# Expert stage of a mixture-of-experts layer: the tokens' rows stationary, the gate and up weights moving

## The chip, the cores and the metric

One core of a Trainium2 chip runs the whole program. The metric is the device time of one execution in microseconds; the median of several executions is compared. TensorE (PE) multiplies: an operand of 128x128 is loaded and stays (stationary, a weight load), the other streams past it column by column (moving), and the result lands in PSUM, eight banks of 512 float32 a partition. ACT (ScalarE) and DVE (VectorE) read PSUM and write SBUF. SP (SyncE) and POOL (GpSimd) issue DMAs here.

## The reference

One layer of a hybrid encoder for 1024 prompt rows and 64 sample rows, model width 1024: three token mixers, then a mixture of experts, then a norm. The change lies in the experts: each row goes to 2 of 16 experts of inner width 256, all in float32.

```
hf = h.reshape(B * T, D)                        # D = 1024
... top group, top 2 experts in it -> combine (rows x 16)
for e in range(N_EXPERTS):                      # 16
    he = jax.nn.silu(hf @ p['w_exp_gate'][e]) * (hf @ p['w_exp_up'][e])     # D_FF_EXPERT = 256
    out = out + combine[:, e:e + 1] * (he @ p['w_exp_down'][e])
```

## The kernel before, in words

The routing stage sorts the chosen rows by expert and pads each expert to whole tiles of 128 rows, MT = 32 tiles in all. `owner_i` holds the expert of each tile, `row_token` the rows in it. `stage_experts` (from L2407) then runs over the 32 tiles, with two buffers (parity b) of everything:

- SP loads (`load`, L2436) the tile's gate and up weights into `w_in` and its down weights into `w_down`, 1 MB each. The load for tile t + 2 waits until tile t's gate and up matmuls are over (`gu_psum`), that of down until its down matmuls are (`down_psum`). In between it stores finished tiles (`store`, L2447) to `ys_dram`.
- POOL gathers the tile's rows with an indirect DMA into `x` (L2468), as soon as the turns of the tile two before are over.
- TensorE takes, in program order: `gate_up(t)` (L2482), `turn(t + 1)` (L2473), `down(t)` (L2493), and so on; the order is written out by hand, in a loop of two tiles. `turn` makes 8 transposes of 128x128, into two PSUM banks, so that the model dimension lies on the partitions (`xt`). `gate_up` has a block of the weights stationary and the 128 rows of `xt` moving: 4 x 8 matmuls of 128 columns. So gate and up come out with the inner dimension (256, as two blocks of 128) on the partitions. `down` has `hid` stationary and the down weights moving: 2 x 2 matmuls of 512 columns.
- ACT unloads the first half of the turned rows (`unload`, L2525), takes the silu of the gate half (`silu_of`, L2531) and unloads half of down's result (`store_half`, L2537). DVE unloads the other half of the turns (L2565), multiplies silu and up into `hid` (`hidden`, L2571), and unloads the other half of down's result (L2577). Both keep to the order hidden or silu (t), unload (t + 1), store_half (t).
- Each parity has a bank for gate and up (`ps[2 + b]`) and two for down (`ps[4 + 2 * b]`, `ps[5 + 2 * b]`).

After it, `stage_combine` gathers each row's two results and adds them.

Of the kernel before, what the change touches and what calls it, by code (L numbers as in the profile page):

```python
# [20 lines left out]
P = 128  # L21
# [2385 lines left out]
def stage_experts(nc, g, d):  # L2407


    with ExitStack() as ctx:  # L2410
# [3 lines left out]
        def sem(name):  # L2414
            return (g.kept if name in SOFTWARE_DMA else ctx).enter_context(nc.semaphore("ex_" + name))

        w_in = sb("w_in", [P, 2, 2, KD, FF])
        w_down = sb("w_down", [P, 2, FF // P, D])
        x = sb("x", [P, 2, D])
        xt = sb("xt", [P, 2, KD, P])  # L2420
        silu = sb("silu", [P, 2, 2 * P])
        hid = sb("hid", [P, 2, FF // P, P])
        y = sb("y", [P, 2, D])
        S = {n: sem(n) for n in "in_loaded0 in_loaded1 down_loaded0 down_loaded1 x_loaded0 x_loaded1 turned xt_out gu_psum silu hid down_psum y_out stored0 stored1".split()}
        pair = lambda name: (S[name + "0"], S[name + "1"])
        in_loaded, down_loaded, x_loaded, stored = pair("in_loaded"), pair("down_loaded"), pair("x_loaded"), pair("stored")
        ps = [ctx.enter_context(nc.psum_tensor(f"ex_ps{b}", [P, 512], F32)) for b in range(8)]
# [6 lines left out]
        @block.sync  # L2434
        def _(sp):
            def load(t, b, rounds):  # L2436

                if rounds is not None:
                    sp.wait_ge(S["gu_psum"], rounds)
                e = sp.value_load(g.owner_i[0:1, bass.ds(t, 1)], min_val=0, max_val=NE - 1)  # L2440
                sp.dma_start(w_in[:, b, 0], gate_view[:, bass.ds(e * KD, KD), :]).then_inc(in_loaded[b], 16)
                sp.dma_start(w_in[:, b, 1], up_view[:, bass.ds(e * KD, KD), :]).then_inc(in_loaded[b], 16)
                if rounds is not None:
                    sp.wait_ge(S["down_psum"], rounds * 2)
                sp.dma_start(w_down[:, b], down_view[:, bass.ds(e * (FF // P), FF // P), :]).then_inc(down_loaded[b], 16)

            def store(t, b, count):  # L2447
                sp.wait_ge(S["y_out"], count)
                sp.dma_start(ys_view[:, bass.ds(t, 1), :], y[:, b:b + 1]).then_inc(stored[b], 16)

            load(0, 0, None)
            load(1, 1, None)
            with sp.Fori(1, MT // 2) as r:
                for b in range(2):
                    load(r * 2 + b, b, r * 2 + (b - 1))

                    store(r * 2 + (b - 2), b, r * 4 + (2 * b - 2))
            for b in range(2):
                store(MT - 2 + b, b, 2 * MT - 2 + 2 * b)
            for b in range(2):  # L2460
                sp.wait_ge(stored[b], 8 * MT)

        @block.gpsimd
        def _(pool):
            for t in range(MT):
                if t >= 2:
                    pool.wait_ge(S["turned"], t - 1)
                nc.gpsimd.indirect_dma_start(x[:, t % 2], None, g.h2_dram,  # L2468
                                             bass.IndirectOffsetOnAxis(ap=g.row_token[:, t:t + 1], axis=0)).then_inc(x_loaded[t % 2], 16)

        @block.tensor
        def _(pe):
            def turn(t, b, rounds, freed):  # L2473

                pe.wait_ge(x_loaded[b], rounds)
                if freed is not None:
                    pe.wait_ge(S["xt_out"], freed)
                for k in range(KD):
                    last = nc.tensor.transpose(ps[k // 4][:, P * (k % 4):P * (k % 4) + P], x[:, b, P * k:P * k + P], g.ident[:])
                last.then_inc(S["turned"], 1)  # L2480

            def gate_up(t, b, rounds, freed):  # L2482
                pe.wait_ge(in_loaded[b], rounds)
                pe.wait_ge(S["xt_out"], t * 2 + 2)
                if freed is not None:
                    pe.wait_ge(S["hid"], freed)
                for m in range(4):
                    for k in range(KD):
                        last = nc.tensor.matmul(ps[2 + b][:, P * m:P * m + P], w_in[:, b, m // 2, k, P * (m % 2):P * (m % 2) + P], xt[:, b, k],  # L2489
                                                start=m == 0 and k == 0, stop=m == 3 and k == KD - 1, skip_group_check=True)  # L2490
                last.then_inc(S["gu_psum"], 1)

            def down(t, b, rounds, freed):  # L2493
                pe.wait_ge(down_loaded[b], rounds)
                pe.wait_ge(S["hid"], t + 1)
                if freed is not None:
                    pe.wait_ge(S["y_out"], freed)
                for c in range(2):
                    for k in range(FF // P):
                        last = nc.tensor.matmul(ps[4 + 2 * b + c][:], hid[:, b, k], w_down[:, b, k, 512 * c:512 * c + 512],  # L2500
                                                start=k == 0, stop=k == FF // P - 1)
                    last.then_inc(S["down_psum"], 1)

            turn(0, 0, 16, None)
            gate_up(0, 0, 32, None)
            turn(1, 1, 16, 2)
            down(0, 0, 16, None)
            gate_up(1, 1, 32, None)
            turn(2, 0, 32, 4)
            down(1, 1, 16, None)  # L2510
            with pe.Fori(1, MT // 2 - 1) as r:
                for b in range(2):
                    gate_up(r * 2 + b, b, r * 32 + 32, r * 2 + (b - 1))
                    turn(r * 2 + (b + 1), 1 - b, r * 16 + (16 + 16 * b), r * 4 + (2 * b + 2))
                    down(r * 2 + b, b, r * 16 + 16, r * 4 + (2 * b - 2))
            t = MT - 2
            gate_up(t, 0, 16 * MT, t - 1)
            turn(t + 1, 1, 8 * MT, 2 * t + 2)
            down(t, 0, 8 * MT, 2 * t - 2)
            gate_up(t + 1, 1, 16 * MT, t)  # L2520
            down(t + 1, 1, 8 * MT, 2 * t)

        @block.scalar
        def _(act):
            def unload(t, b, freed):  # L2525
                act.wait_ge(S["turned"], t + 1)
                if freed is not None:
                    act.wait_ge(S["gu_psum"], freed)
                nc.scalar.activation(xt[:, b, 0:4], ps[0][:].rearrange("p (k t) -> p k t", k=4), ACT.Copy).then_inc(S["xt_out"], 1)

            def silu_of(t, b, freed):  # L2531
                act.wait_ge(S["gu_psum"], t + 1)
                if freed is not None:
                    act.wait_ge(S["hid"], freed)
                nc.scalar.activation(silu[:, b], ps[2 + b][:, 0:2 * P], ACT.Silu).then_inc(S["silu"], 1)  # L2535

            def store_half(t, b, freed):  # L2537
                act.wait_ge(S["down_psum"], t * 2 + 1)
                if freed is not None:
                    act.wait_ge(stored[b], freed)  # L2540
                nc.scalar.activation(y[:, b, 0:512], ps[4 + 2 * b][:], ACT.Copy).then_inc(S["y_out"], 1)

            act.preload_act_table(ACT.Silu)
            unload(0, 0, None)
# [18 lines left out]
        @block.vector  # L2563
        def _(dve):
            def unload(t, b, freed):  # L2565
                dve.wait_ge(S["turned"], t + 1)
                if freed is not None:
                    dve.wait_ge(S["gu_psum"], freed)
                nc.vector.tensor_copy(xt[:, b, 4:8], ps[1][:].rearrange("p (k t) -> p k t", k=4)).then_inc(S["xt_out"], 1)

            def hidden(t, b, freed):  # L2571
                dve.wait_ge(S["silu"], t + 1)
                if freed is not None:
                    dve.wait_ge(S["down_psum"], freed)
                nc.vector.tensor_tensor(hid[:, b].rearrange("p k t -> p (k t)"), silu[:, b], ps[2 + b][:, 2 * P:], ALU.mult).then_inc(S["hid"], 1)  # L2575

            def store_half(t, b, freed):  # L2577
                dve.wait_ge(S["down_psum"], t * 2 + 2)
                if freed is not None:
                    dve.wait_ge(stored[b], freed)  # L2580
                nc.vector.tensor_copy(y[:, b, 512:], ps[5 + 2 * b][:]).then_inc(S["y_out"], 1)

            unload(0, 0, None)
            hidden(0, 0, None)
            unload(1, 1, None)
            store_half(0, 0, None)
            hidden(1, 1, None)
            unload(2, 0, 1)
            store_half(1, 1, None)
            with dve.Fori(1, MT // 2 - 1) as r:  # L2590
                for b in range(2):
                    hidden(r * 2 + b, b, r * 4 + (2 * b - 2))
                    unload(r * 2 + (b + 1), 1 - b, r * 2 + b)
                    store_half(r * 2 + b, b, r * 16)
            t = MT - 2
            hidden(t, 0, 2 * t - 2)
            unload(t + 1, 1, t)
            store_half(t, 0, 8 * t)
            hidden(t + 1, 1, 2 * t)
            store_half(t + 1, 1, 8 * t)  # L2600


# [241 lines left out]
```

## Time and profile before

| | us |
|---|---|
| median of 3 runs | 2373.51 (2373.3 to 2375.67) |
| the profiled execution | 2377.59 |
| its span | 2375.5 |
| expert stage, starts of its first turn and of its last down matmul | 1914.8, 2301.0 |
| mean granted clock of TensorE over the span | 0.941 |

Times in the profile are microseconds from the start of the span, unless they are marked ns. PE is TensorE's matmuls, PEld its weight loads, SPq and POOLq the sequencers that issue DMAs. `out<-in` names tiles by the program's names; for a matmul the moving operand stands before the stationary one. A granted clock of 1.00 is 2.4 GHz, 0.50 is 1.2 GHz.

### The profile page before, as it was taken

The numbers are of one execution on the slowest core, as the hardware profiler recorded it, in microseconds if no ns is written. First come the engines' busy times: TensorE is split into PE (matmuls) and PEld (weight loads), VectorE is DVE, ScalarE is ACT, GpSimd is POOL, SyncE is SP. The second block draws the span as 40 slices with busy tenths as digits, with TensorE's granted clock in tenths as the row PEclk, the third lists the DMA queues.
The fourth block names the chain that finished last, engine by engine and source line by source line (L and its number), as shares of the span: only waits on it lengthen the run. The fifth ranks groups of instructions, "written<-read, shape, count | busy, mean of one in ns | idle before, by whom it ended". The sixth has DMA issues, their size and how long they took to land. (4 is left out here: it accounts for less than half of the span.)

```text
span 2375.5 us, 26287 instructions
## 1 busy us (share of the span) xinstructions
PE 2087.1 (88%) x10411; PEld 1413.2 (59%) x10411; DVE 707.9 (30%) x1540; ACT 399.3 (17%) x850; POOL 187.9 (8%) x226
## 2 busy tenths in 40 slices
PE   6998599899969997996599999699699589999976
PEld 3663365544446654654498888466344368888852
DVE  3747503102061111332244544211133511111117
ACT  4120110022040001222122121300011111111102
POOL 2000000000000001200121221000100000000015
PEclk8999799999989998997799999899799789999998
DMA  8085320310010102115500000101420089999975
GB/s 271 28 164 182 123 73 1 75 36 0 0 32 27 40 13 37 36 36 1 19 10 10 1 1 10 45 27 40 156 80 36 14 302 355 349 355 352 353 249 198
DMA packets 196860, 245.70 MB, mean 103 GB/s; under 512 B 34759, under 2 KB 164247, under 8 KB 194679
## 3 DMA queue, kind: packets, MB, share of 16 engines
q1 hardware_dynamic: 188184, 214.51, 31.2%
q0 software_dynamic: 8592, 30.01, 3.4%
q8 instruction: 61, 1.00, 0.2%
q14 instruction: 23, 0.19, 0.0%
HBM read 212.28 MB, written 31.04 MB: 102 GB/s over the span
## 5 line engine op out<-in xcount | busy, mean ns | idle before, releaser
L2489 PEld LDWEIGHTS ex_ps<-ex_xt,ex_w_in 128*128 128x128 f32 x2048 | 235.0, 193 | 18.0 <-issue 14.8
L2489 PE MATMUL ex_ps<-ex_xt,ex_w_in 128*128 128x128 f32 x2048 | 235.3, 276 | 2.8 <-DMA ex_w_in<-in_w_exp_up 2.8
L1474 PE MATMUL cv_ps<-h,cv_w 128*128 128x364 f32 (+1 forms) x576 | 181.0, 477 | 16.5 <-DMA cv_w<-in_w_in 16.5
L1474 PEld LDWEIGHTS cv_ps<-h,cv_w 128*128 128x128 f32 x576 | 111.3, 194 | 85.4 <-DMA cv_w<-in_w_in 17.1
L2134 PE MATMUL pj_ps<-pj_w_out,mix 128*128 128x512 f32 (+1 forms) x288 | 127.2, 601 | 23.3 <-DMA pj_w_out<-in_w_out 23.3
L940 PE MATMUL b_gate_ps<-h,b_merge_w 128*128 128x364 f32 (+1 forms) x384 | 123.1, 474 | 7.5 <-DMA b_merge_w<-in_w_br_b 7.5
L940 PE MATMUL a_gate_ps<-h,a_merge_w 128*128 128x364 f32 (+1 forms) x384 | 122.6, 473 | 6.8 <-DMA a_merge_w<-in_w_br_a 6.8
L2500 PE MATMUL ex_ps<-ex_w_down,ex_hid 128*128 128x512 f32 x256 | 118.2, 604 | 6.4 <-DVE ex_hid L2575 4.3
L459 PE MATMUL fr_ps<-h,fr_w_gate 128*128 128x364 f32 (+1 forms) x384 | 121.8, 476 | 0.0
L2134 PEld LDWEIGHTS pj_ps<-pj_w_out,mix 128*128 128x128 f32 (+1 forms) x288 | 53.2, 187 | 92.1 <-issue 68.2
L940 PEld LDWEIGHTS b_gate_ps<-h,b_merge_w 128*128 128x128 f32 x384 | 74.0, 193 | 52.5 <-DMA b_merge_w<-in_w_br_b 7.7
L940 PEld LDWEIGHTS a_gate_ps<-h,a_merge_w 128*128 128x128 f32 x384 | 73.7, 192 | 51.5 <-DMA a_merge_w<-in_w_br_a 6.9
L459 PEld LDWEIGHTS fr_ps<-h,fr_w_gate 128*128 128x128 f32 x384 | 72.8, 192 | 51.0 <-issue 10.3
L2500 PEld LDWEIGHTS ex_ps<-ex_w_down,ex_hid 128*128 128x128 f32 x256 | 46.0, 189 | 59.7 <-issue 55.6
L2575 DVE TENSOR_TENSOR ex_hid<-ex_silu,ex_ps 128x256 f32<-128x256 f32 x32 | 13.5, 421 | 225.4 <-ACT ex_silu L2535 225.4
L1862 PE MATMUL gd_ps<-gd_w_gate,h 128*128 128x128 f32 x576 | 70.0, 275 | 0.0
L1228 PE MATMUL gla_ps<-h,branch 128*128 128x364 f32 (+1 forms) x192 | 60.3, 477 | 7.9 <-DMA branch<-in_w_in 7.9
L1862 PEld LDWEIGHTS gd_ps<-gd_w_gate,h 128*128 128x128 f32 x576 | 67.1, 192 | 0.0
L1228 PE MATMUL gla_ps<-w_va,h 128*128 128x512 f32 x144 | 64.9, 613 | 0.0
L428 PE MATMUL fr_ps<-h,branch 128*128 128x360 f32 (+1 forms) x192 | 61.0, 482 | 3.1 <-ACT h L573 3.1
L946 PE MATMUL a_br_ps<-branch,a_merge_w 128*128 128x364 f32 (+1 forms) x192 | 62.4, 468 | 0.0
L946 PE MATMUL b_br_ps<-branch,b_merge_w 128*128 128x364 f32 (+1 forms) x192 | 62.4, 468 | 0.0
(467 smaller groups left out, 2763.8 us busy)
## 6 DMA issues: line engine op xcount, KB each, us to landing
ex_w_in<-in_w_exp_gate SPq DMA_DIRECT2D x32, 1024.0 KB, 8.5
ex_w_in<-in_w_exp_up SPq DMA_DIRECT2D x32, 1024.0 KB, 11.2
ex_w_down<-in_w_exp_down SPq DMA_DIRECT2D x32, 1024.0 KB
fr_y_cols<-in_w_ada SPq DMA_DIRECT2D x8, 2048.0 KB, 7.6
ys_dram<-ex_y SPq DMA_DIRECT2D x32, 512.0 KB, 10.7
cv_w<-in_w_in SPq DMA_DIRECT2D x12, 512.0 KB, 4.5
glu_w_br<-in_w_ada SPq DMA_DIRECT2D x5, 1024.0 KB, 5.9
mix<-in_x_prompt SPq DMA_DIRECT2D x8, 512.0 KB, 10.7
```

What stands on the lines that cost most here:

```text
L428: last = nc.tensor.matmul(ps[6 + q % 2][:, 0:width], w_u[:, k, P * ct:P * ct + P], g.h[:, k, at:at + width], start=k == 0, stop=k == KD - 1)
L459: last = nc.tensor.matmul(ps[n][:, 0:width], w_gate[:, j % 2, k], g.h[:, k, at:at + width], start=k == 0, stop=k == KD - 1)
L940: last = nc.tensor.matmul(gate_ps[n][:, 0:width], w[b][:, k], g.h[:, k, at:at + width], start=k == 0, stop=k == KD - 1)
L946: last = nc.tensor.matmul(br_ps[n][:, 0:width], w[b][:, KD + k], g.branch[:, k, at:at + width], start=k == 0, stop=k == KB - 1)
L1228: last = nc.tensor.matmul(to, lhs, rhs, start=k == 0, stop=k == KD - 1)
L1474: last = nc.tensor.matmul(ps[n][:, 0:width], w[:, j % 2, k], g.h[:, k, at:at + width], start=k == 0, stop=k == KD - 1)
L1862: last = nc.tensor.matmul(ps[7][:, q], g.h[:, k, P * t:P * t + P], w_gate[:, c % 2, k], start=q == 0 and k == 0, stop=q == PER_TILE - 1 an ...
L2134: last = nc.tensor.matmul(ps[2 * (i % 2) + c][0:n], g.mix[:, k, P * i:P * i + n], w[:, k, 512 * c:512 * c + 512], start=k == 0, stop=k == ...
L2489: last = nc.tensor.matmul(ps[2 + b][:, P * m:P * m + P], w_in[:, b, m // 2, k, P * (m % 2):P * (m % 2) + P], xt[:, b, k], start=m == 0 and ...
L2500: last = nc.tensor.matmul(ps[4 + 2 * b + c][:], hid[:, b, k], w_down[:, b, k, 512 * c:512 * c + 512], start=k == 0, stop=k == FF // P - 1)
L2575: nc.vector.tensor_tensor(hid[:, b].rearrange("p k t -> p (k t)"), silu[:, b], ps[2 + b][:, 2 * P:], ALU.mult).then_inc(S["hid"], 1)
```

## The change

`gate_up` swaps its operands: a 128x128 block of `xt` is stationary, and the gate and up weights of that block of the model dimension move, 512 columns in one matmul, 8 matmuls a tile. To have them side by side, `w_in` puts the 256 gate columns and the 256 up columns of a block next to each other. The result has the 128 rows on the partitions. DVE's product therefore goes to a new tile `hid_rows`; TensorE turns it with two transposes (`turn_hid`) into bank `ps[6]`, and DVE copies them to `hid` (`hidden_cols`). `turn` is parted into `turn_low` and `turn_high`, 4 transposes each, with `turn_hid` between them. ACT's unload waits for `low_turned`, DVE's and POOL's gather for `high_turned`. Down's result now uses `ps[4]` and `ps[5]` for both parities. The core of the diff:

```diff
-        w_in = sb("w_in", [P, 2, 2, KD, FF])
+        w_in = sb("w_in", [P, 2, KD, 2, FF])
...
-                sp.dma_start(w_in[:, b, 0], gate_view[:, bass.ds(e * KD, KD), :]).then_inc(in_loaded[b], 16)
-                sp.dma_start(w_in[:, b, 1], up_view[:, bass.ds(e * KD, KD), :]).then_inc(in_loaded[b], 16)
+                sp.dma_start(w_in[:, b, :, 0], gate_view[:, bass.ds(e * KD, KD), :]).then_inc(in_loaded[b], 16)
+                sp.dma_start(w_in[:, b, :, 1], up_view[:, bass.ds(e * KD, KD), :]).then_inc(in_loaded[b], 16)
...
             def gate_up(t, b, rounds, freed):
                 pe.wait_ge(in_loaded[b], rounds)
                 pe.wait_ge(S["xt_out"], t * 2 + 2)
                 if freed is not None:
+                    pe.wait_ge(S["hid_rows"], freed)
+                for k in range(KD):
+                    last = nc.tensor.matmul(ps[2 + b][:], xt[:, b, k], w_in[:, b, k].rearrange("p g f -> p (g f)"), start=k == 0, stop=k == KD - 1)
+                last.then_inc(S["gu_psum"], 1)
+
+            def turn_hid(t, b, freed):
+                pe.wait_ge(S["hid_rows"], t + 1)
+                if freed is not None:
                     pe.wait_ge(S["hid"], freed)
-                for m in range(4):
-                    for k in range(KD):
-                        last = nc.tensor.matmul(ps[2 + b][:, P * m:P * m + P], w_in[:, b, m // 2, k, P * (m % 2):P * (m % 2) + P], xt[:, b, k],
-                                                start=m == 0 and k == 0, stop=m == 3 and k == KD - 1, skip_group_check=True)
-                last.then_inc(S["gu_psum"], 1)
+                for k in range(FF // P):
+                    last = nc.tensor.transpose(ps[6][:, P * k:P * k + P], hid_rows[:, b, P * k:P * k + P], g.ident[:])
+                last.then_inc(S["hid_turned"], 1)
...
                     gate_up(r * 2 + b, b, r * 32 + 32, r * 2 + (b - 1))
-                    turn(r * 2 + (b + 1), 1 - b, r * 16 + (16 + 16 * b), r * 4 + (2 * b + 2))
-                    down(r * 2 + b, b, r * 16 + 16, r * 4 + (2 * b - 2))
+                    turn_low(r * 2 + (b + 1), 1 - b, r * 16 + (16 + 16 * b), r * 4 + (2 * b + 2))
+                    turn_hid(r * 2 + b, b, r * 2 + b)
+                    turn_high(r * 2 + (b + 1), 1 - b)
+                    down(r * 2 + b, b, r * 16 + 16, r * 4 + 2 * b)
...
             def hidden(t, b, freed):
                 dve.wait_ge(S["silu"], t + 1)
                 if freed is not None:
+                    dve.wait_ge(S["hid_turned"], freed)
+                nc.vector.tensor_tensor(hid_rows[:, b], silu[:, b], ps[2 + b][:, FF:], ALU.mult).then_inc(S["hid_rows"], 1)
+
+            def hidden_cols(t, b, freed):
+                dve.wait_ge(S["hid_turned"], t + 1)
+                if freed is not None:
                     dve.wait_ge(S["down_psum"], freed)
-                nc.vector.tensor_tensor(hid[:, b].rearrange("p k t -> p (k t)"), silu[:, b], ps[2 + b][:, 2 * P:], ALU.mult).then_inc(S["hid"], 1)
+                nc.vector.tensor_copy(hid[:, b].rearrange("p k t -> p (k t)"), ps[6][:, 0:2 * P]).then_inc(S["hid"], 1)
```

In DVE's loop `hidden_cols` stands right behind `hidden`, ahead of `unload` of the next tile and `store_half`.

## Rows read from the trace of the kernel before

**Rows 1.** The page, its header.

```profile
span 2375.5 us, 26287 instructions
...
```

**Rows 2.** Windows: start:end us, length, busy us (x instructions) by engine, PEclk, DMA share, GB/s.

```profile
...
1953.24:2274.32 321.08, 316.32 (x2160) 258.31 (x2160) 47.33 (x82) 42.33 (x82) 25.24 (x27) 1.00 1.01 352
...
```

**Rows 3.** Waits of TensorE, expert stage: who, for whom, us in total, times, longest.

```profile
...
PE ex_ps L2479 <- DMA ex_x<-h_dram,row_token: 8.3, 1, 8.3
PE ex_ps L2500 <- DVE ex_hid L2575: 4.3, 14, 0.3
PE ex_ps L2489 <- DMA ex_w_in<-in_w_exp_up: 2.8, 1, 2.8
...
```

**Rows 4.** Waits of SP's queue, expert stage, same columns.

```profile
...
SPq L2440 <- PE ex_ps L2489: 152.4, 30, 5.9
...
```

**Rows 5.** Timeline, two tiles: start us, us, instructions, count, idle before and its releaser.

```profile
...
2106.68 1.04 PE L2479 MATMUL ex_ps<-ident,ex_x 128*128 128x128 f32 x8
2106.88 0.38 ACT L2535 ACTIVATE ex_silu<-ex_ps 128x256 f32<-128x256 f32 x1 [8.18 <-PE ex_ps L2489]
2107.29 0.42 DVE L2575 TENSOR_TENSOR ex_hid<-ex_silu,ex_ps 128x256 f32<-128x256 f32 x1 [6.77 <-ACT ex_silu L2535]
...
2107.75 0.69 DVE L2569 COPY ex_xt<-ex_ps 128x512 f32<-128x512 f32 x1
...
2107.77 3.70 PE L2500 MATMUL ex_ps<-ex_w_down,ex_hid 128*128 128x512 f32 x8
...
2108.14 0.56 SPq L2442 DMA_DIRECT2D ex_w_in<-in_w_exp_up  x1
...
2111.31 7.31 PE L2489 MATMUL ex_ps<-ex_xt,ex_w_in 128*128 128x128 f32 x64
...
2118.45 1.04 PE L2479 MATMUL ex_ps<-ident,ex_x 128*128 128x128 f32 x8
2118.73 0.38 ACT L2535 ACTIVATE ex_silu<-ex_ps 128x256 f32<-128x256 f32 x1 [8.34 <-PE ex_ps L2489]
2119.24 0.42 DVE L2575 TENSOR_TENSOR ex_hid<-ex_silu,ex_ps 128x256 f32<-128x256 f32 x1 [7.04 <-ACT ex_silu L2535]
...
2119.79 3.70 PE L2500 MATMUL ex_ps<-ex_w_down,ex_hid 128*128 128x512 f32 x8 [0.31 <-DVE ex_hid L2575]
...
```

**Rows 6.** Lines, 1953 to 2277 us: count, busy us, mean ns, idle before.

```profile
...
L2489 PE MATMUL ex_ps<-ex_xt,ex_w_in 128*128 128x128 f32 x1728 | 197.3, 275 | 0.0
L2489 PEld LDWEIGHTS ex_ps<-ex_xt,ex_w_in 128*128 128x128 f32 x1728 | 197.2, 192 | 12.9 <-issue 12.9
...
```

**Rows 7.** Tile ex_ps: count, ns min/median/max, first and last start us.

```profile
...
L2479 PE MATMUL ex_ps<-ident,ex_x x256: 272/273/476, 1914.8 to 2285.8; 128*128 128x128 f32 x128
...
L2500 PE MATMUL ex_ps<-ex_w_down,ex_hid x256: 592/592/697, 1929.4 to 2301.0; 128*128 128x512 f32 x128
...
```

**Rows 8.** DMA, 1953 to 2277 us: rate in 40 slices; issues, us to landing.

```profile
...
GB/s 336 338 380 351 334 385 345 340 379 326 329 372 337 351 360 361 348 355 377 332 343 381 343 322 381 339 345 388 331 347 378 341 346 349 344 363 354 365 339 343
...
ex_w_in<-in_w_exp_up SPq DMA_DIRECT2D x28, 1024.0 KB, 11.2
...
ex_x<-h_dram,row_token POOLq DMA_INDIRECT x27, 8.2
```

**Rows 9.** Windows of the combine stage, columns as in rows 2.

```profile
...
2340.50:2346.00 5.50, 3.70 (x8) 1.44 (x8) 5.46 (x7) 1.44 (x3) 5.02 (x4) 1.00 0.82 286
...
2355.30:2359.00 3.70, 0.01 (x1) 0.00 (x0) 3.70 (x5) 0.50 (x3) 2.31 (x1) 1.00 0.35 142
2359.00:2366.00 7.00, 6.86 (x8) 1.55 (x8) 6.69 (x8) 2.89 (x6) 2.37 (x2) 0.53 0.19 75
...
```

**Rows 10.** Timeline of TensorE in the combine stage, columns as in rows 5.

```profile
...
2340.53 3.70 PE L2674 MATMUL co_ps<-co_rows,co_weights 128*128 128x512 f32 x8 [1.84 <-DVE co_weights L2694]
...
2359.13 6.86 PE L2674 MATMUL co_ps<-co_rows,co_weights 64*64 64x512 f32 x8 [3.82 <-DVE co_weights L2694]
...
```

More of the change, by code:

```diff
@@ L2420, in stage_experts @@
         xt = sb("xt", [P, 2, KD, P])
-        silu = sb("silu", [P, 2, 2 * P])
+        silu = sb("silu", [P, 2, FF])
+        hid_rows = sb("hid_rows", [P, 2, FF])
         hid = sb("hid", [P, 2, FF // P, P])
         y = sb("y", [P, 2, D])
-        S = {n: sem(n) for n in "in_loaded0 in_loaded1 down_loaded0 down_loaded1 x_loaded0 x_loaded1 turned xt_out gu_psum silu hid down_psum y_out stored0 stored1".split()}
+        S = {n: sem(n) for n in "in_loaded0 in_loaded1 down_loaded0 down_loaded1 x_loaded0 x_loaded1 low_turned high_turned xt_out gu_psum silu hid_rows hid_turned hid down_psum y_out stored0 stored1".split()}
         pair = lambda name: (S[name + "0"], S[name + "1"])
@@ L2466, in _ @@
                 if t >= 2:
-                    pool.wait_ge(S["turned"], t - 1)
+                    pool.wait_ge(S["high_turned"], t - 1)
                 nc.gpsimd.indirect_dma_start(x[:, t % 2], None, g.h2_dram,
@@ L2472, in _, with turn_low @@
         def _(pe):
-            def turn(t, b, rounds, freed):
+            def turn_low(t, b, rounds, freed):
                 pe.wait_ge(x_loaded[b], rounds)
@@ L2477, in turn, with turn_high @@
                     pe.wait_ge(S["xt_out"], freed)
-                for k in range(KD):
-                    last = nc.tensor.transpose(ps[k // 4][:, P * (k % 4):P * (k % 4) + P], x[:, b, P * k:P * k + P], g.ident[:])
-                last.then_inc(S["turned"], 1)
+                for k in range(4):
+                    last = nc.tensor.transpose(ps[0][:, P * k:P * k + P], x[:, b, P * k:P * k + P], g.ident[:])
+                last.then_inc(S["low_turned"], 1)
+            def turn_high(t, b):
+                for k in range(4):
+                    last = nc.tensor.transpose(ps[1][:, P * k:P * k + P], x[:, b, P * (4 + k):P * (5 + k)], g.ident[:])
+                last.then_inc(S["high_turned"], 1)
             def gate_up(t, b, rounds, freed):
@@ L2485, in gate_up @@
                 if freed is not None:
-                    pe.wait_ge(S["hid"], freed)
-                for m in range(4):
-                    for k in range(KD):
-                        last = nc.tensor.matmul(ps[2 + b][:, P * m:P * m + P], w_in[:, b, m // 2, k, P * (m % 2):P * (m % 2) + P], xt[:, b, k],
-                                                start=m == 0 and k == 0, stop=m == 3 and k == KD - 1, skip_group_check=True)
-                last.then_inc(S["gu_psum"], 1)
+                    pe.wait_ge(S["hid_rows"], freed)
[5 more added lines that the diff above has]
+                if freed is not None:
+                    pe.wait_ge(S["hid"], freed)
+                for k in range(FF // P):
+                    last = nc.tensor.transpose(ps[6][:, P * k:P * k + P], hid_rows[:, b, P * k:P * k + P], g.ident[:])
+                last.then_inc(S["hid_turned"], 1)
             def down(t, b, rounds, freed):
@@ L2499, in down @@
                     for k in range(FF // P):
-                        last = nc.tensor.matmul(ps[4 + 2 * b + c][:], hid[:, b, k], w_down[:, b, k, 512 * c:512 * c + 512],
+                        last = nc.tensor.matmul(ps[4 + c][:], hid[:, b, k], w_down[:, b, k, 512 * c:512 * c + 512],
                                                 start=k == 0, stop=k == FF // P - 1)
                     last.then_inc(S["down_psum"], 1)
-            turn(0, 0, 16, None)
+            turn_low(0, 0, 16, None)
+            turn_high(0, 0)
             gate_up(0, 0, 32, None)
-            turn(1, 1, 16, 2)
+            turn_low(1, 1, 16, 2)
+            turn_hid(0, 0, None)
+            turn_high(1, 1)
             down(0, 0, 16, None)
             gate_up(1, 1, 32, None)
-            turn(2, 0, 32, 4)
-            down(1, 1, 16, None)
+            turn_low(2, 0, 32, 4)
+            turn_hid(1, 1, 1)
+            turn_high(2, 0)
+            down(1, 1, 16, 2)
             with pe.Fori(1, MT // 2 - 1) as r:
@@ L2513, in _ @@
                     gate_up(r * 2 + b, b, r * 32 + 32, r * 2 + (b - 1))
-                    turn(r * 2 + (b + 1), 1 - b, r * 16 + (16 + 16 * b), r * 4 + (2 * b + 2))
-                    down(r * 2 + b, b, r * 16 + 16, r * 4 + (2 * b - 2))
+                    turn_low(r * 2 + (b + 1), 1 - b, r * 16 + (16 + 16 * b), r * 4 + (2 * b + 2))
+                    turn_hid(r * 2 + b, b, r * 2 + b)
+                    turn_high(r * 2 + (b + 1), 1 - b)
+                    down(r * 2 + b, b, r * 16 + 16, r * 4 + 2 * b)
             t = MT - 2
             gate_up(t, 0, 16 * MT, t - 1)
-            turn(t + 1, 1, 8 * MT, 2 * t + 2)
-            down(t, 0, 8 * MT, 2 * t - 2)
+            turn_low(t + 1, 1, 8 * MT, 2 * t + 2)
+            turn_hid(t, 0, t)
+            turn_high(t + 1, 1)
+            down(t, 0, 8 * MT, 2 * t)
             gate_up(t + 1, 1, 16 * MT, t)
-            down(t + 1, 1, 8 * MT, 2 * t)
+            turn_hid(t + 1, 1, t + 1)
+            down(t + 1, 1, 8 * MT, 2 * t + 2)
         @block.scalar
@@ L2525, in unload @@
             def unload(t, b, freed):
-                act.wait_ge(S["turned"], t + 1)
+                act.wait_ge(S["low_turned"], t + 1)
                 if freed is not None:
@@ L2533, in silu_of @@
                 if freed is not None:
-                    act.wait_ge(S["hid"], freed)
-                nc.scalar.activation(silu[:, b], ps[2 + b][:, 0:2 * P], ACT.Silu).then_inc(S["silu"], 1)
+                    act.wait_ge(S["hid_rows"], freed)
+                nc.scalar.activation(silu[:, b], ps[2 + b][:, 0:FF], ACT.Silu).then_inc(S["silu"], 1)
             def store_half(t, b, freed):
@@ L2540, in store_half @@
                     act.wait_ge(stored[b], freed)
-                nc.scalar.activation(y[:, b, 0:512], ps[4 + 2 * b][:], ACT.Copy).then_inc(S["y_out"], 1)
+                nc.scalar.activation(y[:, b, 0:512], ps[4][:], ACT.Copy).then_inc(S["y_out"], 1)
             act.preload_act_table(ACT.Silu)
@@ L2565, in unload @@
             def unload(t, b, freed):
-                dve.wait_ge(S["turned"], t + 1)
+                dve.wait_ge(S["high_turned"], t + 1)
                 if freed is not None:
@@ L2580, in store_half @@
                     dve.wait_ge(stored[b], freed)
-                nc.vector.tensor_copy(y[:, b, 512:], ps[5 + 2 * b][:]).then_inc(S["y_out"], 1)
+                nc.vector.tensor_copy(y[:, b, 512:], ps[5][:]).then_inc(S["y_out"], 1)
             unload(0, 0, None)
             hidden(0, 0, None)
+            hidden_cols(0, 0, None)
             unload(1, 1, None)
@@ L2587, in _ @@
             hidden(1, 1, None)
+            hidden_cols(1, 1, None)
             unload(2, 0, 1)
@@ L2591, in _ @@
                 for b in range(2):
-                    hidden(r * 2 + b, b, r * 4 + (2 * b - 2))
+                    hidden(r * 2 + b, b, r * 2 + (b - 1))
+                    hidden_cols(r * 2 + b, b, r * 4 + (2 * b - 2))
                     unload(r * 2 + (b + 1), 1 - b, r * 2 + b)
@@ L2595, in _ @@
             t = MT - 2
-            hidden(t, 0, 2 * t - 2)
+            hidden(t, 0, t - 1)
+            hidden_cols(t, 0, 2 * t - 2)
             unload(t + 1, 1, t)
             store_half(t, 0, 8 * t)
-            hidden(t + 1, 1, 2 * t)
+            hidden(t + 1, 1, t)
+            hidden_cols(t + 1, 1, 2 * t)
             store_half(t + 1, 1, 8 * t)
```

## The prediction

> **What bounds the kernel now.** I read the header of the page first (span 2375.5 us, [rows 1]), then the stage that the diff touches, in five views.
>
> The stretch of the expert stage that repeats without disturbance is 321.08 us long and holds 2160 matmuls [rows 2]. One tile takes 64 matmuls for gate and up, 8 turns and 8 for down, 80 in all, so these are 27 tiles at 11.89 us. TensorE is busy 316.32 of the 321.08 us, and its granted clock is 1.00, which is 2.4 GHz. But the DMA share is 1.01 at 352 GB/s too, so it has to be settled which of the two sets the pace. The waits do that: in the whole stage TensorE waited for landed data twice, 8.3 us for the first rows and 2.8 us for the first weights, both at the start; in the loop it waits for DVE's `ex_hid`, 4.3 us in 14 tiles [rows 3]. SP's queue on the other hand waited 152.4 us, in 30 loads, for the gate and up matmuls to free the weight buffer [rows 4]. So the transfers follow TensorE, with little to spare. TensorE's program order is the path, and any time in which it has nothing to run is paid.
>
> Two neighbouring tiles show the order [rows 5]. Gate and up run from 2111.31 to 2118.45, 7.14 us, or 0.1116 us for each of 64. From the start of the turns to the first down matmul it takes 1.09 us in one tile (2106.68 to 2107.77) and 1.34 in the next (2118.45 to 2119.79). From there to the next gate and up it takes 3.54 (2107.77 to 2111.31). The sum is 7.14 + 1.215 + 3.54 = 11.895, the period above. In the middle piece the 8 turns need (1.04 - 0.27) / 7 = 0.11 us each, 0.88 in all, and lie beside a chain on other engines: gate and up end, ACT's silu (0.38), DVE's product (0.42), first down matmul. That chain ends last, by 0.2 to 0.45 us.
>
> **The change part by part.**
>
> *Gate and up, wide.* Each matmul call before is two matmul instructions in the trace (1728 for 27 tiles of 32 calls, [rows 6]); the 8 calls after give 16 instructions of 512 columns a tile, against 64 of 128: the same columns. The trace has the new form already: down is 128x512 f32 with weights moving, 8 in 3.70 us, an instruction taking 0.592 and 0.697 where it waits for its own weight load [rows 5, 7]. So the spacing is (3.70 - 0.697) / 7 = 0.429 us. 16 x 0.429 = 6.86, against 7.14: 0.28 us less a tile. The far ends: nothing gained, if the new stream holds only the old pace per column (4 x 0.1116 = 0.446), and 0.28. I take 0.27, since the row is the same shape and type.
>
> *The inner rows turned.* The old product wrote `hid` in the layout that down wants. Now it writes rows, and before down can start there come two transposes and a DVE copy out of PSUM. TensorE does them in order between the turns, so what is queued behind the new wait on `hid_rows` is `turn_high`, down and the next tile's gate and up, that is everything. Step by step, from the point at which down starts now:
> - Two transposes: spacing 0.11, an end-to-end time of 0.27 for the last [rows 5, 7], and 0.105 for a weight load that nothing covers (0.697 - 0.592): 0.485. Ends: 0.38 with the load covered, 0.59 if the first takes the 0.476 of the slowest turn [rows 7].
> - TensorE to DVE: 0.03 as at the `ex_xt` copy (turns end 2106.68 + 1.04, copy starts 2107.75), up to 0.11 as from gate and up to silu (2118.62 to 2118.73) [rows 5]. Mean 0.07.
> - The copy of 128x256: the product of that size takes 0.42, the copy of 512 takes 0.69 [rows 5]. I take 0.42; ends 0.35 (half the long copy) and 0.69.
> - DVE to TensorE: 0.06 and 0.13 in the two tiles (2107.71 to 2107.77, 2119.66 to 2119.79) [rows 5]. Mean 0.10.
>
> Sum 0.485 + 0.07 + 0.42 + 0.10 = 1.075 us a tile; ends 0.82 and 1.52. Nothing hides it. The old cover moves, too: `turn_low` (4 x 0.11) runs beside silu and product and leaves TensorE idle some 0.65 to 0.9 us before the transposes; `turn_high` (0.44) runs beside the copy, ends before it, and so costs nothing by itself.
>
> *Waits and queues that move.* None of these ends late, so each is costed at nothing. GpSimd's gather now waits for `high_turned`, about 1.1 us later than `turned`; it lands 8.2 us after issue [rows 8] and its rows are wanted nearly two periods later. SP's loads still wait for the end of gate and up: the up half is issued 1.3 us after the end of gate and up (2106.84 to 2108.14, [rows 5]) and lands 11.2 later [rows 8], at 12.5, and is wanted at 2 x 11.9 - 7.1 = 16.7. DVE's `ex_xt` copy moves behind the new copy, to about 3 us after gate and up, and is wanted when down is over, at about 5.8. The two down banks shared by both parities are emptied during the next gate and up. The interleaved weight layout changes where each load lands, not its bytes; if it slowed the transfers, that would count only from the point at which 4 MiB (2 weight loads, down weights, rows in and out) no longer fit into the period, which itself grows by 0.8. I take nothing; ends as in the third rival.
>
> *Sum.* 1.075 - 0.27 = 0.805 us a tile; every one of the 32 tiles has the chain, the last without any turns beside it. 32 x 0.805 = 25.8 us. The profiled execution took 2377.59 (span 2375.5 and 2.1 around it), so by it 2403.4; it lies 4.1 above the median of the runs shown, and against 2373.51 the forecast is 2399.3 us, 1.1% slower.
>
> *Two rules of the Trainium skill against the rows.* The trace shows the narrow stream with its weight loads busy as long as its matmuls, 197.2 and 197.3 us [rows 6]. The Trainium skill ("TensorE: Matmul & The Clock Gate", section "Back-to-back issue gap") has 81 ns a matmul at 128 columns and 131 ns at 512 in sustained streams, so one wide for four narrow would take 0.40 of the time; the row of down, wide and spaced 0.429, gives 0.96. What the rule would make of the time is the second rival. In the same stage turns and waits of 1.1 to 1.3 us a tile leave the clock at 1.00 [rows 2, 5]. The same page ("Part 4: PE-mode transpose") says that transposes do not count as activity for the clock; the change stretches the part with transposes alone, and that is the first rival.
>
> **The rivals.**
> 1. *The clock falls.* From the last gate and up matmul to the first down there would be 2.1 to 2.45 us with only transposes. In the combine stage TensorE stood idle 1.84 us before 8 wide matmuls, and these took 3.70 us at clock 1.00; after 3.82 us idle 8 of the same columns on 64 rows took 6.86, at 0.53 (1.2 GHz) [rows 9, 10]. Ours lies between, nearer the first, with some work in it. Price if it falls in every tile: 3.16 us x 32 = 101, so about 2500.
> 2. *The wide stream is much faster, and the kernel too.* If the pace of gate and up is set by its 64 weight loads, 16 instead of 64 could cut it far below 6.86. It pays from a spacing of (7.14 - 1.075) / 16 = 0.38 us. The period can then shrink only to what the transfers allow: at the 388 GB/s of the fastest slice [rows 8] instead of 352, 11.89 x 352 / 388 = 10.8 us, so 32 x 1.1 = 35 us less, 2338. Against it: down has the shape, and 0.429.
> 3. *No change: the transfers are the bound.* If the DMA share of 1.01 [rows 2] means that the period is theirs, 0.8 us more on TensorE would lie in their shadow: 2373.5. Against it: no wait for landed weights after the start [rows 3], and SP waiting for TensorE [rows 4].
>
> **How the numbers follow.** Forecast 0.87, first rival 0.05, second 0.04, third 0.04. The ends of the chain and of the gain give 0.82 - 0.28 = 0.54 to 1.52 a tile, 17 to 49 us, 2391 to 2422. The upper end needs the long copy's time and the slowest transpose in every tile, so I stop at 1.3 (42 us), and set the lower end 2 us lower for the spread of the runs: 2389 to 2415. What lies outside is the three rivals and a little. This kernel's measurement can tell about 0.2%, 4.7 us, from no change: slower 0.92, within 0.04, faster 0.04.
>
> **What would show it.** After: 512 gate and up matmul instructions of 128x512 spaced 0.43; gate and up near 6.9 us a tile; first down 2.1 to 2.5 us after gate and up instead of 1.09 and 1.34; period 12.7; DMA near 330 GB/s; TensorE waiting for the product and the copy in each tile; clock 1.00. A spacing under 0.38, a first down under 1.6, or a clock below 1.00 in the stage would prove me wrong.

## The result, and the profile after

| | before | after |
|---|---|---|
| median of 4 runs each | 2374.59 us (2373.3 to 2376.44) | 2396.18 us (2394.94 to 2397.76) |
| the profiled execution, its span | 2377.59, 2375.5 | 2394.94, 2393.2 |
| one tile in the loop of the expert stage | 11.892 us | 12.599 us |

The changed kernel is slower: 21.6 us by the medians, a ratio of 1.0091 with a 95% interval of 1.0073 to 1.0108 (17 to 26 us). The forecast was 2399.3, 25.8 us slower. The two spans alone differ by 17.7 only, because the profiled execution of after came to the stage 6 us earlier (its first turn starts at 1908.7, before at 1914.8), in code that the change does not touch. So the reading goes by the stage, and there by the distance from one down to the next: before, 27 tiles in 321.08 us [rows 2]; after, the starts of down at 1950.59 and 2278.16, 26 tiles apart, give 12.599. The difference, 0.707, times 32 is 22.6 us. (Neighbouring tiles differ, 11.77 and 12.03 us before, 12.47 and 12.73 after, so an odd number of tiles leaves 0.005 us open.)

The same windows view as [rows 2], of after (start and end, length, busy time by engine with its instructions, granted clock, DMA share, GB/s):

```profile
...
1953.20:2280.00 326.80, 307.30 (x884) 145.68 (x883) 56.85 (x104) 40.17 (x78) 24.35 (x26) 1.00 0.95 333
...
```

The clock is 1.00 as before. The transfers fell from 352 to 333 GB/s and their share from 1.01 to 0.95: the stage got slower and they had less to do in a microsecond. In the waits of TensorE and of SP's queue (columns as in [rows 3, 4]) the loop has no transfer that TensorE waits for; each of the 32 tiles now waits for DVE's product:

```profile
...
PE ex_ps L2501 <- DVE ex_hid_rows L2596: 18.5, 32, 0.9
PE ex_ps L2511 <- issue: 3.7, 15, 0.6
PE ex_ps L2511 <- DVE ex_hid L2602: 0.2, 1, 0.2
```

```profile
...
SPq L2441 <- PE ex_ps L2493: 162.8, 30, 6.0
...
```

The timeline of two tiles, the counterpart of [rows 5] (line numbers are those of the changed kernel: L2479 turn_low, L2501 turn_hid, L2484 turn_high, L2493 gate and up, L2511 down):

```profile
...
2099.42 0.60 PE L2479 MATMUL ex_ps<-ident,ex_x 128*128 128x128 f32 x4
...
2099.70 0.38 ACT L2556 ACTIVATE ex_silu<-ex_ps 128x256 f32<-128x256 f32 x1 [8.06 <-PE ex_ps L2493]
...
2100.20 0.42 DVE L2596 TENSOR_TENSOR ex_hid_rows<-ex_silu,ex_ps 128x256 f32<-128x256 f32 x1 [6.76 <-ACT ex_silu L2556]
...
2100.68 0.44 PE L2501 MATMUL ex_ps<-ident,ex_hid_rows 128*128 128x128 f32 x2 [0.66 <-DVE ex_hid_rows L2596]
...
2100.95 0.60 PE L2484 MATMUL ex_ps<-ident,ex_x 128*128 128x128 f32 x4
2101.25 0.42 DVE L2602 COPY ex_hid<-ex_ps 128x256 f32<-128x256 f32 x1 [0.63 <-PE ex_ps L2501]
...
2101.77 3.67 PE L2511 MATMUL ex_ps<-ex_w_down,ex_hid 128*128 128x512 f32 x8 [0.22 <-issue]
...
2105.28 7.03 PE L2493 MATMUL ex_ps<-ex_w_in,ex_xt 128*128 128x512 f32 x16
...
2112.15 0.60 PE L2479 MATMUL ex_ps<-ident,ex_x 128*128 128x128 f32 x4
...
2112.76 0.42 DVE L2596 TENSOR_TENSOR ex_hid_rows<-ex_silu,ex_ps 128x256 f32<-128x256 f32 x1 [6.50 <-ACT ex_silu L2556]
...
2113.24 0.44 PE L2501 MATMUL ex_ps<-ident,ex_hid_rows 128*128 128x128 f32 x2 [0.49 <-DVE ex_hid_rows L2596]
...
2113.72 0.42 DVE L2602 COPY ex_hid<-ex_ps 128x256 f32<-128x256 f32 x1 [0.53 <-PE ex_ps L2501]
...
2114.24 3.67 PE L2511 MATMUL ex_ps<-ex_w_down,ex_hid 128*128 128x512 f32 x8
...
```

Read it by the starts. Gate and up: 2105.28 to 2112.15, 6.87 us (7.14 before). From its end to down: 2099.42 to 2101.77 and 2112.15 to 2114.24, 2.35 and 2.09 us (1.34 and 1.09 before). Down to the next gate and up: 3.51 (3.54). Inside the chain the first tile has the product's end at 2100.62, the transposes 0.06 later for 0.44, the copy 0.13 after these for 0.42, and down 0.10 after the copy. The part that only the changed kernel has is plain. Note that the idle time printed in brackets is small, 0.66 and 0.22, and that the waits view gives the second wait 3.7 us in all under "issue": the modelled ends of the transposes cover much of the gap. The busy share on the page would mislead altogether: TensorE is busy 88% of the span before and after.

The sizes of the new instructions (ns, minimum, median, maximum, as in [rows 7]) and the landings (as in [rows 8]):

```profile
...
L2493 PE MATMUL ex_ps<-ex_w_in,ex_xt x512: 592/592/1220, 1913.2 to 2313.0; 128*128 128x512 f32 x171
...
L2511 PE MATMUL ex_ps<-ex_w_down,ex_hid x256: 592/592/668, 1925.4 to 2318.6; 128*128 128x512 f32 x128
...
L2501 PE MATMUL ex_ps<-ident,ex_hid_rows x64: 272/300/329, 1924.3 to 2314.7; 128*128 128x128 f32 x64
...
L2602 DVE COPY ex_hid<-ex_ps x32: 423/424/426, 1924.8 to 2315.0; 128x256 f32<-128x256 f32 x32
...
```

```profile
...
ex_w_in<-in_w_exp_up SPq DMA_DIRECT2D x25, 1024.0 KB, 9.6
...
ex_x<-h_dram,row_token POOLq DMA_INDIRECT x25, 7.7
```

### The profile page after: what moved, and what is told of

Read it like the earlier page. It is cut to its first block and busy times, and to the rows that moved or that the text cites. A ratio compares the mean times of both kernels' runs of the same rounds, so it can differ in the third digit from the quotient of the medians.

```text
span 2393.2 us, 23436 instructions
## 1 busy us (share of the span) xinstructions
PE 2094.6 (88%) x8939; PEld 1287.8 (54%) x8939; DVE 721.6 (30%) x1572; ACT 399.3 (17%) x850; POOL 188.4 (8%) x226
## 5 line engine op out<-in xcount | busy, mean ns | idle before, releaser
L2493 PE MATMUL ex_ps<-ex_w_in,ex_xt 128*128 128x512 f32 x512 | 228.1, 599 | 2.6 <-DMA ex_w_in<-in_w_exp_up 2.6
L2493 PEld LDWEIGHTS ex_ps<-ex_w_in,ex_xt 128*128 128x128 f32 x512 | 98.3, 192 | 126.9 <-issue 123.9
L2511 PE MATMUL ex_ps<-ex_w_down,ex_hid 128*128 128x512 f32 x256 | 117.5, 601 | 5.9 <-issue 3.7
L2596 DVE TENSOR_TENSOR ex_hid_rows<-ex_silu,ex_ps 128x256 f32<-128x256 f32 x32 | 13.5, 421 | 217.8 <-ACT ex_silu L2556 217.8
L2511 PEld LDWEIGHTS ex_ps<-ex_w_down,ex_hid 128*128 128x128 f32 x256 | 46.0, 189 | 58.4 <-issue 58.4
```

The source lines that it names most:

```text
L2493: last = nc.tensor.matmul(ps[2 + b][:], xt[:, b, k], w_in[:, b, k].rearrange("p g f -> p (g f)"), start=k == 0, stop=k == KD - 1)
L2511: last = nc.tensor.matmul(ps[4 + c][:], hid[:, b, k], w_down[:, b, k, 512 * c:512 * c + 512], start=k == 0, stop=k == FF // P - 1)
L2596: nc.vector.tensor_tensor(hid_rows[:, b], silu[:, b], ps[2 + b][:, FF:], ALU.mult).then_inc(S["hid_rows"], 1)
```

## The experiments

Theory A: TensorE's program order is the path; transposes, copy and the two crossings between engines stand on it with nothing beside them, and the wide gate and up gives 0.27 us back. Rivals: B, the operands' exchange or the wide stream costs time or gives it for another reason; C, the transfers set the pace; E, the parted turn matters; D and F are named where they are tested. Each ratio is to the kernel before, run beside it on the same chip (medians of 2372.7 to 2374.0 us on the three chips used); the period is read from the starts of down in each trace.

| run | us | ratio to before (95%) | period, us |
|---|---|---|---|
| without the turn of the inner rows | 2361.32 | 0.9946 (0.9933 to 0.996) | 11.580 |
| rows stationary, 128 columns at a time | 2404.62 | 1.0123 (1.0108 to 1.0139) | 12.878 |
| before with the interleaved weights | 2374.38 | 0.9999 (0.999 to 1.0008) | 11.893 |
| after, turn not parted | 2392.35 | 1.0076 (1.0062 to 1.0089) | 12.600 |
| after, down a tile later | 2360.34 | 0.9949 (0.9935 to 0.9963) | 11.396 |
| before, down a tile later | 2365.43 | 0.997 (0.9959 to 0.9981) | 11.453 |
| after, copy made twice | 2405.68 | 1.014 (1.0123 to 1.0157) | 12.931 |
| after, once more | 2395.11 | 1.0094 (1.0078 to 1.0111) | 12.600 |

**Without the turn of the inner rows.** The other parts of the change stay.

```diff
...
-                        last = nc.tensor.matmul(ps[4 + c][:], hid[:, b, k], w_down[:, b, k, 512 * c:512 * c + 512],
+                        last = nc.tensor.matmul(ps[4 + c][:], hid_rows[:, b, P * k:P * k + P], w_down[:, b, k, 512 * c:512 * c + 512],
...
-                    turn_hid(r * 2 + b, b, r * 2 + b)
...
-                    hidden_cols(r * 2 + b, b, r * 4 + (2 * b - 2))
...
```

> The changed kernel without the turn of the inner rows: no two transposes, no copy to hid; down takes hid_rows as its stationary operand directly, so the inner rows are not in the layout that the reference's product wants (that part of the computation is left out). Theory A (TensorE's program order is the path, the added time is the chain transposes - copy, and the wide gate and up gives a little back): the chain of 1.0 us a tile goes, the 0.3 us of gate and up stays; period 11.6 us, 32 x 0.3 = 9.6 us under before, about 2365. Rival B (the wide stream itself or the interleaved weights cost the time): no better than before, 2375 or more. Rival C (the transfers limit the stage at 11.9 us a tile): 2374, like before, with TensorE waiting for landed weights.

TensorE's timeline:

```profile
...
2082.91 0.60 PE L2478 MATMUL ex_ps<-ident,ex_x 128*128 128x128 f32 x4
2083.34 0.60 PE L2483 MATMUL ex_ps<-ident,ex_x 128*128 128x128 f32 x4
2084.18 3.70 PE L2502 MATMUL ex_ps<-ex_w_down,ex_hid_rows 128*128 128x512 f32 x8 [0.23 <-DVE ex_hid_rows L2582]
2087.71 7.03 PE L2492 MATMUL ex_ps<-ex_w_in,ex_xt 128*128 128x512 f32 x16
2094.58 0.60 PE L2478 MATMUL ex_ps<-ident,ex_x 128*128 128x128 f32 x4
...
2095.67 3.70 PE L2502 MATMUL ex_ps<-ex_w_down,ex_hid_rows 128*128 128x512 f32 x8
...
```

From gate and up to down 1.27 and 1.09 us (2082.91 to 2084.18, 2094.58 to 2095.67), where before had 1.34 and 1.09; gate and up still 6.87 (2087.71 to 2094.58). The kernel is faster than before, 2361 us; by the period 32 x 0.312 = 10.0 us, which the interval (9.5 to 16 us) holds. Taking the chain away takes away the whole loss, so B falls. C falls too: the transfers ran at 358 GB/s here, above the 352 of before:

```profile
...
1953.24:2274.32 321.08, 317.23 (x890) 150.38 (x889) 49.34 (x84) 43.84 (x84) 24.35 (x26) 1.00 1.01 358
...
```

**Rows stationary, 128 columns at a time.** Gate and up of the changed kernel cut into four:

```diff
...
-                for k in range(KD):
-                    last = nc.tensor.matmul(ps[2 + b][:], xt[:, b, k], w_in[:, b, k].rearrange("p g f -> p (g f)"), start=k == 0, stop=k == KD - 1)
+                for m in range(4):
+                    for k in range(KD):
+                        last = nc.tensor.matmul(ps[2 + b][:, P * m:P * m + P], xt[:, b, k], w_in[:, b, k, m // 2, P * (m % 2):P * (m % 2) + P],
+                                                start=m == 0 and k == 0, stop=m == 3 and k == KD - 1, skip_group_check=True)
...
```

> The changed kernel, still with the rows of xt stationary and the turn of the inner rows, but gate and up in 32 calls of 128 columns instead of 8 of 512. Theory A: gate and up takes 7.14 us a tile again instead of 6.87, everything else as in the changed kernel: 32 x 0.27 = 8.7 us more than it, about 2405. Rival B (the exchange of the operands gives the 0.27, not the width): as the changed kernel, 2396. Rival D (the wide form gives far more than the spacing says, hidden by the chain): more than 20 us over the changed kernel.

```profile
...
2097.39 7.31 PE L2494 MATMUL ex_ps<-ex_w_in,ex_xt 128*128 128x128 f32 x64
2104.53 0.60 PE L2479 MATMUL ex_ps<-ident,ex_x 128*128 128x128 f32 x4
...
```

7.14 us (2097.39 to 2104.53), as before, though the operands are exchanged. So the width gives the 0.27, not the exchange (B), and no more than that (D): the period is 0.278 longer than after, 8.9 us over 32 tiles, and the medians differ by 8.4. No run parts the width from the number of weight loads that goes with it, 16 instead of 64 a tile.

**The interleaved weights alone.** Of the kernel before, only `w_in`, the two loads into it and the slices read from it change.

```diff
...
-        w_in = sb("w_in", [P, 2, 2, KD, FF])
+        w_in = sb("w_in", [P, 2, KD, 2, FF])
...
```

> The kernel before with one edit: w_in interleaved as in the changed kernel (gate and up columns of a block side by side), both loads and the stationary slices following it. Theory A: the layout costs nothing, 2374 to 2375, and the up half lands 11.2 us after its issue as before. Rival C (interleaved landing slows the transfers or TensorE's weight loads): slower by more than 5 us, with a DMA rate under 345 GB/s in the stage.

No change: ratio 0.9999, and the stage's window and the landing of the up half (11.2 before) are the old ones:

```profile
...
1953.24:2274.32 321.08, 316.31 (x2161) 258.37 (x2160) 47.54 (x81) 42.60 (x81) 24.35 (x26) 1.00 1.00 353
...
```

```profile
...
ex_w_in<-in_w_exp_up SPq DMA_DIRECT2D x27, 1024.0 KB, 11.1
...
```

**The turn not parted, and the changed kernel once more.**

```diff
...
                     turn_low(r * 2 + (b + 1), 1 - b, r * 16 + (16 + 16 * b), r * 4 + (2 * b + 2))
-                    turn_hid(r * 2 + b, b, r * 2 + b)
                     turn_high(r * 2 + (b + 1), 1 - b)
+                    turn_hid(r * 2 + b, b, r * 2 + b)
...
```

> The changed kernel with turn_high put back right behind turn_low, ahead of turn_hid: all 8 turns beside silu and product, none beside the copy. Theory A (the parted turn moves idle time and saves none: the 8 turns take 0.88 us and the inner rows come 1.1 to 1.3 us after gate and up): as the changed kernel, 2395 to 2398, first down 2.1 to 2.4 us after gate and up. Rival E (the parted turn hides 0.44 us a tile behind the copy, which comes out in the open when it is undone): 32 x 0.44 = 14 us more, 2410.

```profile
...
2096.86 0.60 PE L2479 MATMUL ex_ps<-ident,ex_x 128*128 128x128 f32 x4
2097.30 0.60 PE L2484 MATMUL ex_ps<-ident,ex_x 128*128 128x128 f32 x4
2098.12 0.44 PE L2501 MATMUL ex_ps<-ident,ex_hid_rows 128*128 128x128 f32 x2 [0.23 <-DVE ex_hid_rows L2596]
2099.22 3.67 PE L2511 MATMUL ex_ps<-ex_w_down,ex_hid 128*128 128x512 f32 x8 [0.66 <-issue]
...
```

All eight turns run behind gate and up (2096.86), the transposes of the inner rows start 1.26 us after it as in the changed kernel (2099.42 to 2100.68), and then nothing stands beside the copy: down 2.36 us after gate and up, against 2.35. The period is the same to 0.001 us. The parted turn only moves the idle time from one wait to the other. The median of the kernel with the whole turn came out 3.8 us under that of after, which the period does not explain, so the changed kernel was run again:

> The changed kernel once more, unaltered, beside the run above and in more rounds: what of the 3.8 us between it (2396.2) and its form with the whole turn (2392.4) is the kernel's. Theory A (both have the same period in the expert stage, 12.60 us, so nothing is): it comes out at 2392 to 2397 and the two intervals overlap; the periods in the stage are 12.60 again. Rival E (the parted turn costs 3 to 4 us): 2395 to 2398 again, with the interval clear of 1.0076.

Its runs went from 2390.86 to 2396.4. The medians do not decide, for the signs named for both sides came: its interval (1.0078 to 1.0111) overlaps that of the turn not parted (1.0062 to 1.0089), but its median lies in E's 2395 to 2398, and its interval is clear of 1.0076. The traces say more. The period is 12.60 again (25.20 us for two tiles):

```profile
...
2085.71 3.67 PE L2511 MATMUL ex_ps<-ex_w_down,ex_hid 128*128 128x512 f32 x8
...
2110.91 3.67 PE L2511 MATMUL ex_ps<-ex_w_down,ex_hid 128*128 128x512 f32 x8
...
```

The spans of the two profiles of the changed kernel, 2393.2 and 2389.1, differ by 1.9 us ahead of the stage, 1.4 from its first turn to the start of its last down (the first tile, see the last section), and 0.8 behind that. The 3.3 us between after and the whole turn (2389.9) lie in the same places: 1.2, 1.4 and 0.7. So in the loop the parted turn costs nothing. Why seven of the eight runs of the changed kernel took longer than all five with the whole turn, which ran on another chip than the second set, stays open.

**The copy made twice.**

```diff
...
+                nc.vector.tensor_copy(spare[:, b], ps[6][:, 0:2 * P])
                 nc.vector.tensor_copy(hid[:, b].rearrange("p k t -> p (k t)"), ps[6][:, 0:2 * P]).then_inc(S["hid"], 1)
...
```

> The changed kernel with the copy of the turned inner rows made twice, the first time into a spare tile of the same size. Theory A (everything between silu and down is paid in full, since TensorE has nothing else to run): first down 0.42 us later in every tile, period 12.6 + 0.42 = 13.02 us, 32 x 0.42 = 13.6 us over the changed kernel, about 2410. Rival C (part of the chain lies in the shadow of the transfers): less than 7 us over it.

10.6 us over the changed kernel run beside it (2405.68 and 2395.11), and 0.331 us a tile by the period, 10.6 again. The expectation was 13.6. The timeline (engines as named) shows the reason:

```profile
...
2105.56 0.44 PE L2502 MATMUL ex_ps<-ident,ex_hid_rows 128*128 128x128 f32 x2 [0.66 <-DVE ex_hid_rows L2597]
...
2106.13 0.42 DVE L2603 COPY ex_spare<-ex_ps 128x256 f32<-128x256 f32 x1 [0.62 <-PE ex_ps L2502]
2106.47 0.42 DVE L2604 COPY ex_hid<-ex_ps 128x256 f32<-128x256 f32 x1
...
2106.99 3.67 PE L2512 MATMUL ex_ps<-ex_w_down,ex_hid 128*128 128x512 f32 x8 [0.55 <-issue]
...
```

The second copy starts 0.34 us after the first (2106.13, 2106.47), though one takes 0.42 from start to end. What is added is paid in full (C had less than 7), but one more copy right behind another on DVE adds 0.34, not 0.42.

**Down a tile later, in both kernels.** TensorE's order becomes gate and up (t), turns (t + 1), down (t - 1), and in the changed kernel the turn of the inner rows (t); SP, ACT and DVE follow. From the changed kernel's loops, the first of two tiles on TensorE and on SP:

```diff
...
+                gate_up(r * 2, 0, r * 32 + 32, r * 2 + (-1))
+                turn(r * 2 + 1, 1, r * 16 + 16, r * 4 + 2)
+                down(r * 2 + (-1), 1, r * 16, r * 4 + (-2))
+                turn_hid(r * 2, 0, r * 2)
...
+                load_in(r, 0)
+                load_down(r + (-1), 1)
+                store(r + (-2), 1)
...
```

> The changed kernel with down a tile later in TensorE's order: gate and up (t), turns (t+1), down (t-1), turn of the inner rows (t), gate and up (t+1). SP's loads, ACT's and DVE's order follow; nothing is left out. Theory A (the chain costs only because nothing stands beside it): it lies beside turns and down now; period 6.87 + 0.88 + 0.27 + 3.5 = 11.5 us, 0.4 under before, 12 us: about 2362. Rival C (transfers at 352 GB/s are the next bound, at 11.9 us a tile): 2374, with TensorE waiting for ex_w_in or ex_x in the loop. Rival F (the transposes and copies cost by themselves, wherever they stand): 2385 or more.

> The kernel before with the same shift: gate and up (t), turn (t+1), down (t-1). Theory A: the 0.2 to 0.45 us a tile in which TensorE waits for the product go; period 7.14 + 0.88 + 3.54 = 11.56 us, 32 x 0.33 = 11 us under before: about 2364, within 3 us of the shifted changed kernel, since 0.27 for the wide stream stands against 0.22 to 0.27 for two transposes. Rival C (transfers are the next bound): 2374, with TensorE waiting for landed data.

The shifted changed kernel, TensorE's timeline and the stage's window:

```profile
...
2094.61 0.60 PE L2494 MATMUL ex_ps<-ident,ex_x 128*128 128x128 f32 x4
2095.05 0.60 PE L2499 MATMUL ex_ps<-ident,ex_x 128*128 128x128 f32 x4
2095.48 3.60 PE L2526 MATMUL ex_ps<-ex_w_down,ex_hid 128*128 128x512 f32 x8
2098.92 0.38 PE L2516 MATMUL ex_ps<-ident,ex_hid_rows 128*128 128x128 f32 x2
2099.14 7.03 PE L2508 MATMUL ex_ps<-ex_w_in,ex_xt 128*128 128x512 f32 x16
2106.01 0.60 PE L2494 MATMUL ex_ps<-ident,ex_x 128*128 128x128 f32 x4
...
```

```profile
...
1953.24:2274.32 321.08, 321.08 (x958) 156.57 (x957) 58.58 (x112) 43.83 (x84) 24.34 (x26) 1.00 1.02 362
...
```

TensorE is busy 321.08 of 321.08 us; each piece starts when the one before it has streamed. The period is 11.396: 6.87 for gate and up, 0.87 for eight turns, 3.44 for down, 0.22 for two transposes. With work beside it the whole chain costs its two transposes, 0.22 instead of 1.0 us, so F falls. Of the kernels that leave nothing out it is the fastest, 2360.34 us, 12.3 under before (9 to 15 by the interval; 15.9 by the period), and C falls for good: the transfers ran at 362 GB/s, and TensorE waited for no landed data in the loop. The same shift in the kernel before:

```profile
...
2091.46 7.31 PE L2504 MATMUL ex_ps<-ex_xt,ex_w_in 128*128 128x128 f32 x64
2098.60 1.04 PE L2494 MATMUL ex_ps<-ident,ex_x 128*128 128x128 f32 x8
2099.47 3.60 PE L2515 MATMUL ex_ps<-ex_w_down,ex_hid 128*128 128x512 f32 x8
...
```

7.14 (2091.46 to 2098.60), 0.87, 3.44: 11.453. So without waits the old form of gate and up is 0.057 us a tile behind, 0.28 less two transposes. Both periods are 0.1 below what I expected: down now takes 3.44 from its start to the next start, 3.54 before, an amount near the 0.105 of a weight load that stands behind a wait (no down in the loop waits now). By the medians the shifted kernel before gained 7.2 us where 32 x 0.44 = 14 were due, and it is 5.1 us behind the shifted changed kernel where 3 at most were expected and 1.8 follow from the periods. In its profile the stage is 12.6 us shorter (first turn to the start of the last down matmuls), but it began at 1915.9, later than in every other profile here; the code ahead of it is that of before. It was late long before the experts: the matmuls of `glu_ps`, an early stage, start at 349.6 there and between 344.6 and 347.7 in the other profiles. Why was not tested and stays open.

## Why the prediction was right

- *Gate and up, wide.* Forecast 6.86 us a tile with a spacing of 0.429, measured 6.87. The row of another operation with the same shape and type was the right one to go by. The Trainium skill ("TensorE: Matmul & The Clock Gate", section "Back-to-back issue gap") has 81 ns a matmul at 128 columns and 131 ns at 512, from which one wide was estimated at 0.40 of four narrow. That estimate does not hold for these float32 streams: 6.87 to 7.14 is 0.96. Rival 2 falls with the measured spacing.
- *The inner rows turned.* Forecast 1.075 us a tile, measured 2.22 - 1.215 = 1.005. The copy was 0.424 for 0.42. The two transposes took 0.44 for 0.485: the one that waits takes 0.06 more (329 ns against 272), where I had taken the 0.105 of a down matmul. From TensorE to DVE it was 0.13 and 0.04, in the mean 0.085 for 0.07; the 0.03 that went into the forecast was read at an `ex_xt` copy that stood right behind DVE's own product (its end: 2107.71, the copy's start: 2107.75), so it was no clean crossing. And the product reaches TensorE 0.06 later in both tiles, where the old path had 0.13 in one of them.
- *Nothing hides it.* TensorE waits for the product in all 32 tiles; the copy made twice shows that the next link is paid as well, and the parted turn that no cover was gained.
- *Waits and queues that move.* All costed at nothing, and rightly: the up half lands 9.6 us after its issue and the rows 7.7, sooner than before; the interleaved weights cost nothing by themselves; nor do the shared down banks, which stay in the run without the turn of the inner rows, at a period of 11.58.
- *Sum.* 0.805 forecast, 0.707 measured: 0.07 from the chain and 0.03 from down, whose slowest matmul, the one behind the wait, is a little shorter (668 ns against 697).
- *Rival 1, the clock.* It stayed at 1.00 with 2.1 to 2.35 us of nothing but transposes in each tile. Whether the transposes had a part in that is not shown: in the combine stage a wholly idle 1.84 us left it at 1.00 too [rows 9, 10].
- *Rival 3, the transfers.* They followed TensorE (333 GB/s after), and with down a tile later they did 362 GB/s.

## What to carry to other kernels

The exchange of the operands by itself gave nothing here; the wider stream of the same columns that it allowed gave 4% of the stream. So ask first what layout an exchange leaves to the next product. A step that leaves TensorE for another engine and comes back cost its whole latency where TensorE's fixed order had nothing else to run, and only TensorE's own share of it when a tile's worth of other work stood between producer and consumer: the same chain cost 1.0 us a tile here and 0.22 there.

## What the runs showed of the hardware

A fully busy DMA share was no bound here: at a share of 1.01 the transfers moved 352 GB/s in the kernel before, and at 1.02 they moved 362 when TensorE asked for more, without letting it wait.

The first tile of the stage depends on when TensorE's clock rises. In the two profiles of the changed kernel the same 16 wide matmuls took 10.20 and 8.61 us:

```profile
...
1913.20 10.20 PE L2493 MATMUL ex_ps<-ex_w_in,ex_xt 128*128 128x512 f32 x16 [2.55 <-DMA ex_w_in<-in_w_exp_up]
...
```

```profile
...
1911.44 8.61 PE L2493 MATMUL ex_ps<-ex_w_in,ex_xt 128*128 128x512 f32 x16 [2.71 <-DMA ex_w_in<-in_w_exp_up]
...
```

In both the granted clock was 0.50 (1.2 GHz) when they began, as it had been from 1885 us on, through the routing's matmuls and the waits for rows and weights. In the first it rose to 1.00 some 6 us after they began, in the second some 3 us after. Why it rose later in one is not shown. In the first it was 0.56 in the mean from 1915 to 1920 us:

```profile
...
1915.00:1920.00 5.00, 5.00 (x8) 2.10 (x7) 0.00 (x0) 0.00 (x0) 0.00 (x0) 0.56 1.08 365
...
```

That is 1.6 us between two executions of one kernel (the same 16 matmuls took 10.17 us in the profile with the copy made twice, and 8.57 in the one with the whole turn), besides what the stages ahead differ by; for an effect of a few microseconds the period in the stage says more than the span.
